# Earlier requests for the merge's first weights, and the shifted copies on another queue, in a gated attention and convolution layer

**Profile.** The page is one execution under the profiler, slowest core; times in us unless marked ns, Lnnn a source line. Parts: engine busy times, 40 slices in busy tenths (PEclk is TensorE's granted clock), DMA queues, the critical chain, the costliest instruction groups (busy, mean ns, idle before and its releaser), DMA issues.

```text
span 1169.9 us, 22516 instructions; the slowest of 8 cores (1162.9 to 1169.9 us)
## 1 busy us (share of the span) xinstructions
PE 1092.9 (93%) x8326; PEld 664.6 (57%) x8326; DVE 520.5 (44%) x1180; ACT 397.2 (34%) x567; POOL 119.0 (10%) x212
## 2 busy tenths in 40 slices
PE   0798999889999999999999999879999999999997
PEld 0466667655655587766766765435555555554443
DVE  3573566567754112355364364514333333331444
ACT  3342445543111016666666666511111111110211
POOL 0211111111000000011010001301101111000000
PEclk9899999999999999999999999879999999999999
DMA  6969787859543342032020000394368754637443
GB/s 149 210 160 176 163 178 165 179 129 188 120 93 76 76 96 37 28 63 46 19 64 27 2 27 2 38 180 66 56 96 144 137 91 85 121 73 173 151 145 143
DMA packets 56085, 121.98 MB, mean 104 GB/s; under 512 B 6048, under 2 KB 21664, under 8 KB 52896
## 3 DMA queue, kind: packets, MB, share of 16 engines
q0 software_dynamic: 27648, 62.93, 32.8%
q1 hardware_dynamic: 27744, 56.81, 16.0%
q10 hardware_dynamic: 576, 0.70, 0.2%
HBM read 168.05 MB, written 15.27 MB: 157 GB/s over the span
## 4 chain that ended last, share of the span: by engine, by line
PE 84%; DMA 5%; issue 3%; DVE 3%; ACT 3%; SPq 0%; POOL 0%; DVEq 0%; ACTq 0%; POOLq 0%
PE ps L1352 16%; PE ps L823 14%; PE ps L777 11%; PE ps L1417 8%; PE ps L942 7%; PE ps L656 7%; PE ps L911 5%; PE ps L1076 4%; PE ps L1367 4%; PE ps L1356 4%; DMA r<-usc 2%; PE ps L700 2%; DMA hTx<-wop 2%; DMA r<-xf 1%; DMA usc<-uT 1%
## 5 line engine op out<-in xcount | busy, mean ns | idle before, releaser
L918 ACT ACTIVATE r<-ps 128x1024 bf16<-128x1024 f32 (+2 forms) x192 | 185.9, 980 | 109.8 <-PE ps L911 106.1
L1352 PE MATMUL ps<-hTo,wring 128*128 128x448 bf16 x1024 | 205.5, 360 | 5.6 <-DMA wring<-wp 5.6
L164 POOL DMA_DIRECT2D wring<-wp x176 | 93.6, 550 | 701.9 <-PE ps L1352 196.4
L1352 PEld LDWEIGHTS ps<-hTo,wring 128*128 128x128 bf16 x1024 | 101.3, 99 | 104.7 <-issue 14.2
L942 PE MATMUL ps<-r 128*128 128x129 bf16 x1456 | 118.2, 220 | 6.0 <-DVE r L991 1.5
L656 PE MATMUL ps<-hTo,wring 128*128 128x320 bf16 (+1 forms) x768 | 111.4, 308 | 9.6 <-ACT hTo L552 4.0
L1374 ACT ACTIVATE zoz<-zoz 128x448 f32<-128x448 f32 x64 | 36.8, 576 | 237.8 <-DVE zoz L1373 237.8
L942 PEld LDWEIGHTS ps<-r 128*128 128x128 bf16 x1456 | 94.9, 97 | 29.0 <-issue 17.0
L777 PE MATMUL ps<-wring,hTo 128*128 128x256 bf16 x896 | 105.9, 273 | 0.3 <-PE ps L911 0.3
L656 PEld LDWEIGHTS ps<-hTo,wring 128*128 128x128 bf16 x768 | 77.4, 102 | 42.6 <-issue 13.9
L823 PE MATMUL ps<-hTo,wring 128*128 128x448 bf16 x512 | 98.3, 352 | 0.0
(11 more groups left out here) (131 smaller groups left out, 1054.3 us busy)
## 6 DMA issues: line engine op xcount, KB each, us to landing
wring<-wp POOLq DMA_DIRECT2D x176, 256.0 KB, 7.5
r<-xf SPq DMA_DIRECT2D x28, 320.0 KB, 4.3
hTx<-wop POOLq DMA_DIRECT2D x8, 1024.0 KB, 15.5
r<-usc SPq DMA_DIRECT2D x32, 231.2 KB, 8.3
hTo<-xr SPq DMA_DIRECT2D x7, 1024.0 KB, 8.4
r<-xf SPq DMA_DIRECT2D x7, 640.0 KB, 9.2
r<-ks SPq DMA_DIRECT2D x8, 512.0 KB, 4.3
r<-wout POOLq DMA_DIRECT2D x4, 1024.0 KB, 18.1
```

What stands on the lines that cost most here:

```text
L164: eng.dma_start(out=it[1][0], in_=it[1][1]).then_inc(self.dsem[it[2]], 16)
L918: t.op('act', lambda e: e.activation(out=et[:, :, 0:w], in_=src, func=AF.Exp, scale=0.125), reads=[('ps', pb), ('ps', pb + 1)], writes=[(' ...
L1352: t.op('pe', lambda e, dc=dc, k=k, w=w: e.matmul(bank(b0 + k, n), lhsT=w[:, dc, cs], rhs=hTo[:, dc, HALO + c0:HALO + c0 + n], start=(dc == ...
```

**Old kernel.**

- median of 3 runs: 1173.33 us (1170.3 to 1328.04)
- profiled execution: its time, its span: 1171.47 us, 1169.9 us
- spans of cores 0, 2, 4, 6 (first half): 1162.9, 1166.8, 1163.9, 1165.1 us
- spans of cores 1, 3, 5, 7 (second half): 1167.7, 1169.9, 1167.0, 1165.2 us
- TensorE busy, slowest core: 1092.9 us (93%)
- VectorE, ScalarE, GpSimd busy: 520.5, 397.2, 119.0 us
- chain that ended last: TensorE 84%, DMA 5%, issue 3%, VectorE 3%, ScalarE 3%

**Reference program.**

```python
h = rms_norm(x, norm_pre_w, 1e-6)
q, k, v, z_a, u_glu, z_c, ga, gc = split(h @ w_in)            # 2048 -> 11264
# branch A: differential attention, 8 heads, two causal softmax maps each
o = (softmax(q1 k1) - lam * softmax(q2 k2)) @ v
o = rms_norm(o, subln_w, 1e-5) * (1 - lam_init) * silu(z_a)
y_attn = o @ w_o_attn                                          # 1024 -> 2048
# branch B: gated linear unit, causal depthwise convolution over 31 tokens, LayerNorm
u = (u_glu[:, :1024] + b) * sigmoid(u_glu[:, 1024:] + b)
u = silu(layer_norm(conv31(u))) * silu(z_c)
y_conv = u @ w_pw2 + b_pw2                                     # 1024 -> 2048
# merge
m = sigmoid(ga) * y_attn + sigmoid(gc) * y_conv
x = x + rms_norm(m @ w_out, norm_post_w, 1e-6)
```

**Patch.** Panels 28 and 29 (`f_load(0)`, `f_load(1)`) and the first projection weights (`wop_load(0)`, on the second half also `wop_load(1)`) are issued at the start of the fourth quarter of the attention. Panel 30 is issued behind the fill that reads channel group 5 last, panel 31 at the end of the fill. On the second half the shifted copies of groups 1 to 7 are issued by ScalarE's queue in place of SyncE's.

```diff
     def shift_load(cc):
         v = io["usc"][cc].rearrange("(j c) n -> c j n", j=4)
         for i in range(4):
-            tok = t.dma('sp', u4[32 * i:32 * i + 32, :, 0:NU - 3], v[:, :, i:i + NU - 3], reads=[('usc', cc)], writes=[('u4', i)], key='u4')
+            tok = t.dma('act' if NX and cc else 'sp', u4[32 * i:32 * i + 32, :, 0:NU - 3], v[:, :, i:i + NU - 3], reads=[('usc', cc)], writes=[('u4', i)], key='u4')
...
+    def f_load(n):
+        load_panel(P_F + n, n % 4)
+
+    def wop_load(pi):
+        t.dma('pool', wopb[pi % 2].rearrange("p w a n -> p (w a n)"), io["wop"][pi], writes=[('wop', pi % 2)], key=('wop', pi % 2))
+
     att = att_stream()
...
         if g == 3:
             t.handover(oth_res + lnbuf + ['cw', ('lj', 0), ('lj', 1)], ozT_all + [('wop', 0)] + ([('wop', 1)] if NX else []))
+            f_load(0)
+            f_load(1)
+            for k in range(2 if NX else 1):
+                wop_load(k)
...
                     fill += zc_pieces(cc, k, fb)
+                    if (cc, k) == (5, NG - 1):
+                        fill.append(lambda: f_load(2))
...
         assert g < 3 or not turns
+        if g == 3:
+            fill.append(lambda: f_load(3))
...
-    f_load(0)
-    f_load(1)
-    wop_load(0)
-    f_load(2)
-    f_load(3)
...
-        wop_load(1)
+        if not NX:
+            wop_load(1)
```

More of the change, by code:

```diff
@@ L1312, in program @@
         run_first(lazy)
[L1315 to L1319, removed]
     def woutA_load(q4):
```

**Estimate beforehand.** Bound by TensorE standing still for weights: 16 + 1.8 = 18 us won, less 1 to 2 for VectorE, plus 0 to 2 from the copies, takes 1171.5 to 1173.3 us to about 1154 us, range 1147 to 1161.

**After the run.** The edit saved 1.1% of the run time.

The median went from 1172.15 us to 1158.47 us. The ratio is 0.9885, 95% interval 0.9864 to 0.9906: 1.15% faster, 13.7 us. The forecast of 1154 us was 4.5 us too low, inside its range.

The account below looks back on a forecast made before the run.

Parts of the forecast that it names:

- The size of the hole: Merge's start, waits plus slow clock: some 16 us lost on core 3, the same 17 us expected on core 2.
- The clock behind the transposes: 16 tail matmuls behind the merge's transposes, core 3: 4.87 us where 3.1 would do, 1.8 us more to win.
- A late VectorE: Merge: VectorE's normalization of the last two heads may end just behind the first two heads, costing 1 to 2 us.
- The claim that the whole gain reaches the end: Slowest cores of both halves gain alike in the merge, so the 18 us, less 1 to 2, should reach the end.
- The reading that suggested an earlier start: Second half's convolution stage: SyncE issued copies at 195.4, convolution started at 209.9 after 3.19 us of waiting; 0 to 2 us gain.
- The way to a slower time: Seven groups of issues, 3.5 us each, hold up ScalarE's evictions for 24.5 us while 18 us are won: 1180 us.

Follow-up runs that it names:

- the projection weights late: The whole change, but the projection weights of the merge's first heads are asked for after the attention, panels still early: 1163.91 us, ratio 0.9930.

**Why the prediction was right about the merge and missed on the second half.**

**The main cause of the 13.7 us (1172.15 to 1158.47 us) is that TensorE no longer stands for the merge's weights, nor runs slowly after the wait.** With the early weight requests alone the ratio was 0.9881, with the whole change 0.9885; with the queue change alone the kernel was slower, 1.0014 (1.0005 to 1.0024). On core 3 the stretch from the last value product to the transposes shrank from 31.4 to 15.1 us: 8.4 us of waits for panels and projection weights went, and 7.9 us more, since the matmuls between and behind the waits had run with a granted clock of 0.52 in the first 17 us and 0.86 in the next 15 (after: 1.00). On core 2 it was 12.7 us of waits and 4.6 us of slow matmuls.

**The size of the hole, right.** The prediction priced the stretch by the full-speed rows further on: 15.3 us of work in 31.4 us on core 3 and 13.4 in 30.3 us on core 2. The stretches after the change are 15.1 and 13.0 us. From the last value product to the end the even cores won 17.4 us on average, where it said 17.

**The clock behind the transposes, on the odd cores right for core 3 alone.** The prediction added 1.8 us for 16 tail matmuls that took 4.87 us; they now take 3.19. But cores 1, 5 and 7 had run them in 3.19 us before already, and on the first half core 2 took 4.44 us before and after. Core 3 was the slowest core before and had the longest merge: from the last value product to the end the odd cores took 412.0 to 416.7 us, and 397.7 to 397.8 after. Their mean gain is 16.6 us, where 18 was forecast from core 3's 416.7.

**A late VectorE, wrong.** One to two microseconds were taken off in case the normalization of the last two heads ended behind the two merge heads. The transposes follow the products of these two heads with no wait on either half. The forecast for the merge, 18 us less 1 to 2, is still close to the odd cores' 16.6 us, by luck: the gain of core 3 was taken for that of all four, and the deduction that was not needed made up for it.

**The claim that the whole gain reaches the end, the step that failed.** The prediction let both halves gain alike. The even cores' mean span fell by 19.0 us (17.4 in the merge, 1.7 in an attention that took 213.85 us in place of 215.53), the odd cores' by 12.6 us, and an odd core was the slowest in every execution compared. Two things took time back on the odd cores. One is the queue. The prediction had the shifted copies start 1 to 2 us earlier from ScalarE's queue and booked 0 to 2 us of gain. They start later: in ScalarE's program the four issues stand behind both evictions of the convolution before, and these, on core 3, behind an activation that waits for VectorE. On the odd cores the copies for group 6 went out 3.2 to 7.9 us after their buffer was free, and the next convolution waited 3.5 to 6.9 us for them. With the copies on SyncE beside the early weights it was 0.3 to 2.5 us, and only one of the four cores waited, 2.3 us. The reading that suggested an earlier start was a case in which SyncE was itself 2.8 us late, since it was still issuing other loads. The price is 2.0 us of span on the odd cores with the old loads and 3.3 us with the early ones. With SyncE issuing the copies, but not before ScalarE's second eviction, 2.4 of these 3.3 us were lost again though ScalarE issued nothing: it is mostly lateness, and whether the time that ScalarE spends on issuing costs anything stays open.

The other is the attention of the odd cores, 0.9 us longer (310.7 to 311.6 us). It stays at 311.4 us with the early weights alone and 310.7 with the queue change alone, so it belongs to the early loads. That it comes from their places in the list of fill, which change TensorE's order, was read from the programs and not tried by itself.

**The sum.** On the odd cores of the two profiled executions: 16.6 us won in the merge, 0.9 lost in the attention, 3.5 lost ahead of it, 12.2 us in all. Their mean span over the executions compared fell by 12.6 us and the measured time by 13.7.

**The way to a slower time.** Seven groups of issues of 3.5 us, all on the path, would have cost 24.5 us. The queue change alone cost 2.0 us of span: most of the issues lie where TensorE has other products to run. On core 3 with the whole change, only two of the seven convolutions whose copies ScalarE issued waited for them (2.88 and 3.46 us).

The Trainium skill, "DMA: Bandwidth & Descriptors", section "Issuing engines are not separate DMA queues", says that issuing from several engines saves only the time of issuing, since the transfers share the same engines. The traces agree: on core 3 the median time from issue to landing was 8.3 us from SyncE before and 7.6 us from ScalarE after, and what changed the convolution's wait was the moment of the issue.

**What to carry to other kernels.**

Where a stage begins by loading weights, read the stretch from the last product of the stage before to the first product that is free of waits, and price its work by full-speed rows of the same shape: the waits are only a part of what an early request wins, here from half (core 3) to nearly three quarters (core 2), and the matmuls at the lower clock are the rest. Ahead of moving a DMA issue to a computing engine, look at what stands before it in that engine's program: the issue leaves when all of it is done, waits included, and not when its buffer is free. The same holds for the queue that it leaves: SyncE's copies, too, had stood behind other loads. When the cores do different work, sum up the change for each kind of core and take the larger end, from several cores and not from the slowest alone.

**What the runs showed of the hardware.**

A wait of 3.46 us, alone in a stretch of full matmuls, cost about 1.7 us more: on core 7 with the projection weights late, 8 and 32 matmuls behind it took 2.00 and 7.62 us, where 1.68 and 6.22 us are usual. In the same run core 3 waited 3.28 us at the same place and its matmuls took the usual 1.68 and 6.22 us. In the convolution stage a wait of 2.88 us was likewise followed by 64 small matmuls in 4.90 us in place of 3.23, yet after one of 3.46 us they took 3.23: what a wait of this size costs in clock differs from one to the next.
